# A 1-core transformer kernel: norms as products with a diagonal, and ScalarE's weight split ahead of the exponentials in attention

## The chip, the cores and the metric

The kernel runs on one NeuronCore of one Trainium2 chip. The metric is device time in microseconds (us) of one launch, lower is better. All activations stay in on-chip memory (SBUF), and 468 MB of fp32 weights stream in once through a ring of three tiles of 1 MB each.

## The reference

Two blocks of two layers each on x of 256 tokens by 1024 features, all fp32. What matters here is that every sublayer begins with an RMS norm of x:

```python
def rms_norm(x, g):
    y = x * lax.rsqrt(jnp.mean(x * x, axis=-1, keepdims=True) + RMS_EPS)
    return y * g

def first_block(x, c, ...):              # per layer
    mod = (silu(c) @ ada_w[layer] + ada_b[layer]).reshape(B, 3, 3, D)
    h = modulate_pre(x, g[0, 0], mod[:, 0, 0], mod[:, 0, 1])   # norm, * (1 + scale) + shift
    x = gated_post_add(x, swiglu_ffn(h, ...), ...)
    h = modulate_pre(x, ...)
    y = short_conv_mixer(h, ...)         # layer 0; layer 1: nsa_mixer (attention)
    x = gated_post_add(x, y, ...)
    h = modulate_pre(x, ...); x = gated_post_add(x, swiglu_ffn(h, ...), ...)

def second_block(x, ...):                # per layer
    h = h + 0.5 * swiglu(rmsnorm(h, ffn1_norm))
    ... mixer on rmsnorm(h, mix_norm) ...
    h = h + 0.5 * swiglu(rmsnorm(h, ffn2_norm))
```

The attention of layer 1 (nsa_mixer) scores each of 16 heads against compressed, selected and window keys, takes softmaxes, mixes the values and multiplies by w_out.

## The kernel before

**Stages.** The kernel is a fixed list of stages (PLAN), and each engine runs its own program through them in that order: TensorE (PE), VectorE (DVE), ScalarE (ACT), GpSimd (POOL), and SyncE (SP), which only issues the weight DMAs. Semaphores tie them together. The stages are one opening norm, eleven norms ("norm"), seven FFNs after the opening one, a convolution mixer, the K/V projection, the attention ("nsa"), and two mixers of the second block.

**Weights.** A weight half (128 x 1024 fp32) lands in the ring. ScalarE copies it rounded to w_hi (function hi, called by advance), VectorE subtracts to get w_lo (function lo), and TensorE makes three products, high by high, high by low and low by high, in the fast fp32r format. There are three slots for split halves, so ScalarE's hi for a half waits until TensorE has used the half three before it. advance(n) means "split all halves up to number n now, at this place of the engine's program".

**A norm.** x lies with tokens on partitions: pieces 0 and 1 (512 features each) hold tokens 0 to 127 (t = 0), pieces 2 and 3 tokens 128 to 255 (t = 1). ScalarE squares the four pieces and sums each row (square), VectorE adds the sums and takes the reciprocal (inverse), ScalarE takes the root (root), which gives one factor per token in rs. Then x times rs goes into the buffer xs: ScalarE makes the two pieces of t = 0, VectorE those of t = 1 (second_scaled). TensorE turns xs by 128 x 128 transposes, 16 per norm, in the order pieces 0, 2, 1, 3 (turn). The turned chunks j = 0 to 7 (128 features x 256 tokens) lie in PSUM. ScalarE makes the high part of h from them (parts_of_h), in two instructions per chunk where there is a shift and scale, and VectorE the low part. As soon as its 16 transposes are issued, TensorE goes on to the first weight tile (first_tile, 48 matmuls of 256 columns), in which each chunk k waits for the low part of h. In front of the transposes TensorE runs 8 to 18 dummy products of 128 x 128 fp32 (keep_clock; the one before the attention runs the products of compress too), so that its clock does not fall while x is being finished.

Six of the eleven norms, those of the second block, have no shift (st.mod is None, "plain" below). The other five ("modulated") have one. The opening norm (open_norm, open_turn) has no work in front of it.

**Attention.** After the projections the stage runs 16 steps s, one for each pair of heads (s // 2) and half of the tokens (s % 2). In step s ScalarE takes the high part of the output of step s - 1 (high), copies the turned probabilities (copy), runs four exponentials for step s + 2 (exps) and splits at most one weight half (advance). TensorE turns the probabilities of s (turned_), makes the scores of s + 2, multiplies the output of s - 1 by w_out (spread_half) and makes the output of s (values). VectorE takes the low part of the output (low), scales the probabilities of s + 1 (scaled), copies the second part (second_copy, odd s only) and adds the biases for s + 2 (biased). In odd steps TensorE can turn the second half of the probabilities only when ScalarE's copy has emptied the bank.

Of the kernel before, what the change touches and what calls it, by code (L numbers as in the profile page):

```python
# [336 lines left out]
def build(nc, consts_d, vecs_d, c_d, x_d, last_d, cmp_d, lora_d, weights_d, row_d, out_d):  # L337
    with ExitStack() as ctx:
# [118 lines left out]
        xs = carve(23296 - 2048, 4, 512)  # L457
# [136 lines left out]
        def _(pe):  # L594
# [24 lines left out]
            def turn(st):  # L619
# [6 lines left out]
                for o in range(2):  # L626
                    for t in range(2):
                        pe.wait_ge(x_scaled[t], 2 * st.turn + o + 1)
                        for j in range(4 * o, 4 * o + 4):
                            ins = nc.tensor.transpose(chunk(st, j)[:, t * P:(t + 1) * P],  # L630
                                                      xs[:, 2 * t + o, j % 4 * P:(j % 4 + 1) * P], K("ident"))
                            if t == 1:
                                ins.then_inc(turned, 1)

            def open_turn(st):

                pe.wait_ge(consts_landed, 16)
                for o in range(2):
                    for t in range(2):
                        pe.wait_ge(x_scaled[t], o + 1)  # L640
                        for j in range(4 * o, 4 * o + 4):
                            ins = nc.tensor.transpose(half(j // 2, j % 2)[:, t * P:(t + 1) * P],
                                                      xs[:, 2 * t + o, j % 4 * P:(j % 4 + 1) * P], K("ident"))
# [767 lines left out]
        def _(act):  # L1411
# [49 lines left out]
            def norm(st):  # L1461
# [6 lines left out]
                for t in range(2):  # L1468
                    root(st, t)
                    if t == 0:  # L1470
                        act.wait_ge(root_ready, 2 * st.norm + 1)
                    fn(xs[:, t, :], piece(x, t), ACT.Identity, scale=rs[:, 0:1]).then_inc(x_scaled[0], 1)
                parts_of_h(st)

            def open_norm(st):
# [6 lines left out]
                for t in range(2):  # L1482
                    act.wait_ge(root_ready, t + 1)
                    for o in range(2):
                        fn(xs[:, 2 * t + o, :], piece(x, 2 * t + o), ACT.Identity, scale=rs[:, t:t + 1]).then_inc(x_scaled[t], 1)
# [152 lines left out]
            def nsa(st):  # L1638
# [38 lines left out]
                for s in range(16):  # L1677
                    if s:
                        high(s - 1)
                    copy(s)  # L1680
                    if s < 14:
# [3 lines left out]
                    if s < 2:  # L1685
                        advance(st.half + 11 + s)
                    elif s % 2 == 0:
                        advance(st.half + 12 + s // 2)
# [362 lines left out]
        def _(dve):  # L2051
# [140 lines left out]
            def second_scaled(st):  # L2192

                dve.wait_ge(root_ready, 2 * st.norm + 2)
                for o in range(2):
                    ts_(xs[:, 2 + o, :], piece(x, 2 + o), rs[:, 1:2], None, ALU.mult).then_inc(x_scaled[1], 1)

            def norm(st):
# [5 lines left out]
                second_scaled(st)  # L2204
# [998 lines left out]
```

## Time and profile before

| | |
|---|---|
| time, median of 3 runs | 2425.17 us (2424.66 to 2427.56) |
| the profiled execution | 2423.72 us, its span 2421.9 us |
| granted clock of TensorE, mean | 0.991 of 2.4 GHz |
| busy | PE 96%, DVE 72%, ACT 53%, POOL 1% |
| DMA | 480.66 MB, 198 GB/s over the span |

The span is the time from the first to the last instruction, and the run's time holds about 1.8 us more. TensorE is near saturation on average, but the average runs over stages with different limits: in the FFNs of the second block it does not stop, in the attention and around the norms it waits for others.

### The profile page before, as it was taken

To read this page: it belongs to the slowest core of one execution; us is meant where nothing else is said; L and a number is where in the kernel's file an instruction comes from. 1 tells how busy PE (TensorE), PEld (TensorE's weight loads), DVE (VectorE), ACT (ScalarE), POOL (GpSimd) and SP (SyncE) were. 2 spreads that over 40 slices of the span, in tenths; PEclk is the share of its full clock that TensorE was granted. 3 is DMA by queue.
4 is the path that set the end of the run, shared out by engine and by line. 5 is a ranking of instruction groups with operands and counts; after the bars stand their busy time and mean duration, and the time that the engine had idled before them with its cause. 6 is when DMAs were issued, how large, how long until landed. Compare 5 with 4: busy or idle time off the path is not lost.

```text
span 2421.9 us, 44959 instructions
## 1 busy us (share of the span) xinstructions
PE 2316.7 (96%) x16696; PEld 2056.8 (85%) x16696; DVE 1751.8 (72%) x2806; ACT 1278.8 (53%) x1953; POOL 12.2 (1%) x28
## 2 busy tenths in 40 slices
PE   7999899999999889999999999999999999999998
PEld 7888878888888768888889898888888888988887
DVE  6888888888988767766667675666676675757666
ACT  5445454454445556446446573654454475536444
POOL 0000000000000000000000000000000000000000
PEclk9999999999999999999999999999999999999999
DMA  8886978867997315754555441455555543405553
GB/s 328 276 297 229 322 271 288 296 209 283 323 312 273 114 53 172 239 197 157 190 190 175 133 145 48 157 187 187 190 174 190 190 163 125 148 23 174 198 190 124
DMA packets 130437, 480.66 MB, mean 198 GB/s; under 512 B 14608, under 2 KB 14784, under 8 KB 129776
## 3 DMA queue, kind: packets, MB, share of 16 engines
q1 hardware_dynamic: 128448, 467.62, 57.1%
q0 software_dynamic: 1840, 10.93, 1.2%
q8 instruction: 110, 1.80, 0.3%
q14 instruction: 39, 0.32, 0.0%
HBM read 477.41 MB, written 1.07 MB: 198 GB/s over the span
## 4 chain that ended last, share of the span: by engine, by line
PE 76%; DVE 9%; ACT 8%; issue 5%; DMA 2%; SPq 0%; DVEq 0%; ACTq 0%
PE bank L601 74%; ACT work L1413 3%; ACT w_hi L1413 2%; DVE w_lo L2062 2%; DMA ring<-weights 2%; ACT sq L1413 1%; DVE y L2096 1%; PE bank L630 1%; ACT L1413 1%; ACT h_split L1413 1%; PE bank L1227 0%; DVE work L2486 0%; DVE y L2618 0%; DVE work L2413 0%; DVE y L2254 0%
## 5 line engine op out<-in xcount | busy, mean ns | idle before, releaser
L601 PE MATMUL bank<-h_split,w_hi 128*128 128x256 f32 (+1 forms) x5344 | 1157.5, 337 | 30.1 <-DVE w_lo L2062 12.7
L2062 DVE TENSOR_TENSOR w_lo<-ring,w_hi 128x1024 fp32r<-128x1024 f32 x715 | 871.3, 1222 | 371.6 <-ACT w_hi L1413 370.5
L1413 ACT ACTIVATE w_hi<-ring 128x1024 fp32r<-128x1024 f32 x726 | 765.4, 1057 | 630.9 <-PE bank L601 539.9
L601 PEld LDWEIGHTS bank<-h_split,w_hi 128*128 128x128 f32 x5344 | 906.9, 192 | 124.2 <-issue 21.4
L601 PE MATMUL bank<-h_split,w_lo 128*128 128x256 f32 x3896 | 756.8, 284 | 0.1
L601 PEld LDWEIGHTS bank<-h_split,w_lo 128*128 128x128 f32 x3896 | 616.5, 192 | 24.3 <-DVE w_lo L2062 0.5
L1413 ACT ACTIVATE work<-bank 128x512 f32<-128x512 f32 (+1 forms) x266 | 154.8, 586 | 330.3 <-PE bank L601 300.7
L601 PE MATMUL bank<-w_hi,act_hi 128*128 128x512 f32 x704 | 275.5, 391 | 0.2
L601 PE MATMUL bank<-w_lo,act_hi 128*128 128x512 f32 x704 | 274.9, 391 | 0.0
L601 PE MATMUL bank<-w_hi,act_lo 128*128 128x512 f32 x704 | 274.0, 389 | 0.0
L2096 DVE CUSTOM_DVE_ANT_0 y<-ring,v_first 128x1024 f32<-128x1024 f32 x160 | 189.2, 1219 | 1.2 <-DMA ring<-weights 1.2
L2285 DVE TENSOR_TENSOR work<-work,bank 128x512 f32<-128x512 f32 x153 | 105.0, 686 | 112.5 <-ACT work L1413 112.3
L601 PEld LDWEIGHTS bank<-w_hi,act_lo 128*128 128x128 f32 x704 | 132.2, 188 | 28.2
L601 PEld LDWEIGHTS bank<-w_hi,act_hi 128*128 128x128 f32 x704 | 132.5, 188 | 26.2 <-issue 0.9
L601 PEld LDWEIGHTS bank<-w_lo,act_hi 128*128 128x128 f32 x704 | 132.5, 188 | 24.2
L601 PE MATMUL bank<-w_hi,h_split 128*128 128x512 f32 x352 | 116.9, 400 | 7.1 <-DVE w_lo L2062 2.6
L601 PE MATMUL bank<-work 64*64 64x64 f32 (+9 forms) x2452 | 107.9, 249 | 7.7 <-issue 1.8
L601 PEld LDWEIGHTS bank<-work 64*64 64x64 f32 (+6 forms) x2452 | 85.1, 140 | 28.2 <-issue 15.8
L1413 ACT ACTIVATE work<-work 128x256 f32<-128x256 f32 (+5 forms) x125 | 60.3, 503 | 63.7 <-DVE work L2486 34.3
L601 PEld LDWEIGHTS bank<-w_hi,h_split 128*128 128x128 f32 x352 | 66.6, 189 | 25.6 <-DVE h_split L2510 4.2
L1413 ACT ACTIVATE silu_t<-work 128x256 f32<-128x256 f32 x153 | 62.6, 409 | 35.7 <-DVE work L2285 35.7
L601 PE MATMUL bank<-w_lo,h_split 128*128 128x512 f32 x176 | 69.3, 394 | 0.0
(226 smaller groups left out, 1557.0 us busy)
## 6 DMA issues: line engine op xcount, KB each, us to landing
ring<-weights SPq DMA_DIRECT2D x886, 512.0 KB, 4.9
work<-cmp POOLq DMA_DIRECT2D x1, 4096.0 KB, 15.0
sq<-rows POOLq DMA_DIRECT2D x6, 512.0 KB, 7.1
work<-lora POOLq DMA_DIRECT2D x2, 1024.0 KB, 5.1
x<-x_in SPq DMA_DIRECT2D x1, 1024.0 KB, 5.6
out<-y SPq DMA_DIRECT2D x2, 512.0 KB, 2.6
const_sb<-consts POOLq DMA_DIRECT2D x1, 726.0 KB, 7.8
v_first<-c_in SPq DMA_DIRECT2D x1, 512.0 KB, 3.6
```

The source lines that it names most:

```text
L601: return nc.tensor.matmul(out, lhsT, rhs, start=start, stop=stop, skip_group_check=skip)
L630: ins = nc.tensor.transpose(chunk(st, j)[:, t * P:(t + 1) * P], xs[:, 2 * t + o, j % 4 * P:(j % 4 + 1) * P], K("ident"))
L1413: return nc.scalar.activation(out, in_, f, bias=bias, scale=scale, **kw)
L2062: tt(w_lo[q % SLOTS][:, :], ring[n % RING][:, c * HALF:(c + 1) * HALF], w_hi[q % SLOTS][:, :].bitcast(F32), ALU.subtract).then_inc(halves_ ...
L2096: ins = nc.vector.tensor_tensor_reduce(out=y[:, g * D:(g + 1) * D], in0=w[:, g, :], in1=cond[:, :], scale=1.0, scalar=0.0, op0=ALU.mult, o ...
L2285: tt(summed[:, hh % 2], corr[:, hh % 2], both_banks(hh)[:, :, 0], ALU.add).then_inc(sides_summed, 1)
```

## The change

Norms: x is no longer multiplied by rs ahead of the turn. ScalarE multiplies the 128 x 128 identity by rs instead, which gives a diagonal matrix of 128 x 128 for each t, and TensorE multiplies the unscaled piece of x by it, an fp32 product in place of a transpose, with the piece of x as the stationary operand. VectorE's second_scaled is gone. Attention: ScalarE's split of a weight half moves from the end of the even steps (and of step 1) to odd steps, behind copy and in front of exps.

```diff
@@ turn and open_turn (TensorE)
-                        pe.wait_ge(x_scaled[t], 2 * st.turn + o + 1)
+                        pe.wait_ge(x_scaled[t], st.turn + 1)
                         for j in range(4 * o, 4 * o + 4):
-                            ins = nc.tensor.transpose(chunk(st, j)[:, t * P:(t + 1) * P],
-                                                      xs[:, 2 * t + o, j % 4 * P:(j % 4 + 1) * P], K("ident"))
+                            ins = mm(chunk(st, j)[:, t * P:(t + 1) * P], piece(x, 2 * t + o)[:, j % 4 * P:(j % 4 + 1) * P],
+                                     diagonal[:, t, :], True, True)
...
@@ norm and open_norm (ScalarE)
                 for t in range(2):
                     root(st, t)
-                    if t == 0:
-                        act.wait_ge(root_ready, 2 * st.norm + 1)
-                    fn(xs[:, t, :], piece(x, t), ACT.Identity, scale=rs[:, 0:1]).then_inc(x_scaled[0], 1)
+                    diagonal_of(st, t)
                 parts_of_h(st)
+
+            def diagonal_of(st, t):
+
+                act.wait_ge(root_ready, 2 * st.norm + t + 1)
+                fn(diagonal[:, t, :], K("ident"), ACT.Identity, scale=rs[:, t:t + 1]).then_inc(x_scaled[t], 1)
...
@@ nsa (ScalarE)
                     copy(s)
+                    if s % 2:
+                        advance(st.half + 12 + s // 2)
                     if s < 14:
                         exps(s + 2)
                     if s == 14:
                         root_table()
-                    if s < 2:
-                        advance(st.half + 11 + s)
-                    elif s % 2 == 0:
-                        advance(st.half + 12 + s // 2)
+                    if s == 0:
+                        advance(st.half + 11)
...
@@ norm (VectorE)
                 inverse(st, 1)
-                second_scaled(st)
                 lo_part(st.half + 1, 1)
```

TensorE's program in front of a norm of the second block, difference of the two. const_sb is the constant identity, work holds the buffer xs before and the diagonal now, and the first row is keep_clock.

```order
 L601 MATMUL bank<-const_sb 128x128 x10
-L630 MATMUL bank<-const_sb,work 128x128 x16
+L601 MATMUL bank<-work,x 128x128 x16
 L601 MATMUL bank<-h_split,w_hi 128x256 x2
 L601 MATMUL bank<-h_split,w_lo 128x256
```

The 16 instructions stay in their place, and their kind and operands change.

ScalarE's program in a modulated norm, from the last squares on. small holds the sums and the roots (rs).

```order
 L1413 ACTIVATE sq,small<-x 128x512 x4
 L1413 ACTIVATE small<-small 128x1
-L1413 ACTIVATE work<-x,small 128x512
-L1413 ACTIVATE small<-small 128x1
-L1413 ACTIVATE work<-x,small 128x512
+L1413 ACTIVATE work<-const_sb,small 128x128
+L1413 ACTIVATE small<-small 128x1
+L1413 ACTIVATE work<-const_sb,small 128x128
 L1413 ACTIVATE y<-bank,mods,pre_gain 128x256
 L1413 ACTIVATE h_split<-y 128x256
```

Two instructions of 512 columns become two of 128 columns, and the second now serves t = 1.

ScalarE's program in the attention, two steps of it. h_split<-bank is high, work<-bank 128x512 is copy, work<-work is exps (128x128 for an even step, 128x256 for an odd one), and w_hi<-ring is the split. Before:

```order
440 L1413 ACTIVATE work<-work 128x128 x4
441 L1413 ACTIVATE w_hi<-ring 128x1024
442 L1413 ACTIVATE h_split<-bank 128x128
443 L1413 ACTIVATE work<-bank 128x512
444 L1413 ACTIVATE work<-work 128x256 x4
```

Now:

```order
442 L1413 ACTIVATE work<-work 128x128 x4
443 L1413 ACTIVATE h_split<-bank 128x128
444 L1413 ACTIVATE work<-bank 128x512
445 L1413 ACTIVATE w_hi<-ring 128x1024
446 L1413 ACTIVATE work<-work 128x256 x4
```

The split has moved behind high and copy of the odd step, in front of its exponentials.

## Rows read from the trace of the kernel before

**Rows 1.** The page, part 4: the chain that ended last, by engine

```profile
PE 76%; DVE 9%; ACT 8%; issue 5%; DMA 2%; SPq 0%; DVEq 0%; ACTq 0%
```

**Rows 2.** Groups by form, PE: busy us, mean ns of one, then idle before

```profile
L601 PE MATMUL bank<-const_sb 128*128 128x128 f32 x296 | 34.8, 275 | 0.0
L630 PE MATMUL bank<-const_sb,work 128*128 128x128 f32 x176 | 25.7, 303 | 14.0 <-ACT work L1413 14.0
```

**Rows 3.** Groups by form, ACT

```profile
L1413 ACT ACTIVATE work<-x,small 128x512 f32<-128x512 f32 x26 | 18.3, 715 | 0.4
...
L1413 ACT ACTIVATE work<-work 128x128 f32<-128x128 f32 x40 | 14.8, 371 | 14.9 <-DVE work L2486 14.9
```

**Rows 4.** Timeline, a plain norm: start, length, engine, instruction, [idle before, releaser]

```profile
1295.91 2.40 PE L601 MATMUL bank<-const_sb 128*128 128x128 f32 x20
...
1298.06 0.72 ACT L1413 ACTIVATE work<-x,small 128x512 f32<-128x512 f32 x1
...
1298.93 2.05 PE L630 MATMUL bank<-const_sb,work 128*128 128x128 f32 x16 [0.62 <-ACT work L1413]
...
1300.96 0.47 PE L601 MATMUL bank<-h_split,w_hi 128*128 128x256 f32 x2
```

**Rows 5.** The chain that ended last, in order of time: start, length, what

```profile
218.03 6.41 PE bank L601 x48
...
873.84 0.95 ACT w_hi L1413
...
1300.98 5.97 PE bank L601 x48
...
1574.28 177.89 PE bank L601 x976
```

**Rows 6.** Timeline, two modulated norms

```profile
785.32 1.97 PE L630 MATMUL bank<-const_sb,work 128*128 128x128 f32 x16
...
916.08 2.05 PE L630 MATMUL bank<-const_sb,work 128*128 128x128 f32 x16 [2.12 <-ACT work L1413]
...
918.67 0.47 PE L601 MATMUL bank<-h_split,w_hi 128*128 128x256 f32 x2 [0.54 <-DVE h_split L2231]
...
923.57 0.50 PE L601 MATMUL bank<-h_split,w_hi 128*128 128x256 f32 x2 [0.34 <-DVE h_split L2233]
```

**Rows 7.** Timeline, PE: three norms' transposes, and what follows the second's first tile

```profile
215.01 3.02 PE L630 MATMUL bank<-const_sb,work 128*128 128x128 f32 x16 [2.52 <-ACT work L1413]
...
1109.28 3.00 PE L630 MATMUL bank<-const_sb,work 128*128 128x128 f32 x16 [2.51 <-ACT work L1413]
...
1118.52 2.00 PE L601 MATMUL bank<-h_split,w_hi 128*128 128x512 f32 x8
...
2228.91 2.05 PE L630 MATMUL bank<-const_sb,work 128*128 128x128 f32 x16 [0.24 <-ACT work L1413]
```

**Rows 8.** A stretch: length, busy and (count) of each engine, granted clock, DMA, GB/s

```profile
217.00:219.00 2.00, 2.00 (x11) 2.00 (x10) 1.81 (x5) 1.97 (x5) 0.00 (x0) 0.50 0.59 164
```

**Rows 9.** Timeline, the opening

```profile
12.62 3.96 PE L642 MATMUL bank<-const_sb,work 128*128 128x128 f32 x16 [12.62 <-ACT work L1413]
...
19.87 0.58 PE L601 MATMUL bank<-h_split,w_hi 128*128 128x256 f32 x1 [3.29 <-DVE h_split L2142]
...
24.52 0.52 PE L601 MATMUL bank<-h_split,w_hi 128*128 128x256 f32 x2
```

**Rows 10.** Timeline, attention

```profile
837.29 1.51 PE L601 MATMUL bank<-work 128*64 128x128 f32 x18
...
838.68 1.04 ACT L1413 ACTIVATE w_hi<-ring 128x1024 fp32r<-128x1024 f32 x1
...
874.85 0.58 ACT L1413 ACTIVATE work<-bank 128x512 f32<-128x512 f32 x1
...
875.57 0.63 PE L877 MATMUL bank<-const_sb,work 128*128 128x128 f32 x4 [1.15 <-DVE work L2501]
...
877.64 0.51 ACT L1413 ACTIVATE work<-work 128x256 f32<-128x256 f32 x1 [2.21 <-DVE work L2486]
```

More of the change, by code:

```diff
@@ L454, in build @@
         BESIDE = [Engines(steps, f"beside{l}") for l in range(2)]
-        xs = carve(23296 - 2048, 4, 512)
+        diagonal = carve(23296 - 2048, 2, P)
         x_t, opened_silu, opened = (carve(4096 + 2048 * i, 8, TOK) for i in range(3))
@@ L639, in open_turn @@
                     for t in range(2):
-                        pe.wait_ge(x_scaled[t], o + 1)
+                        pe.wait_ge(x_scaled[t], 1)
                         for j in range(4 * o, 4 * o + 4):
-                            ins = nc.tensor.transpose(half(j // 2, j % 2)[:, t * P:(t + 1) * P],
-                                                      xs[:, 2 * t + o, j % 4 * P:(j % 4 + 1) * P], K("ident"))
+                            ins = mm(half(j // 2, j % 2)[:, t * P:(t + 1) * P], piece(x, 2 * t + o)[:, j % 4 * P:(j % 4 + 1) * P],
+                                     diagonal[:, t, :], True, True)
                             if t == 1:
@@ L1481, in open_norm @@
                     root(st, t)
[L1482 to L1485, printed above, removed]
+                    diagonal_of(st, t)
                 for b in range(4):
@@ L2190, in inverse @@
                 nc.vector.reciprocal(ms[:, t:t + 1], ms[:, t:t + 1]).then_inc(inv_ready, 1)
[L2192 to L2196, printed above, removed]
             def norm(st):
```

## The prediction

> **What bounds the kernel now.** I read the page's chain of the work that ended last first: three quarters of it are TensorE [rows 1]. So an edit on TensorE can cost its full length, and an edit on another engine pays only where that engine is on the chain. Then I read the chain in order of time at the places of the change [rows 5]. In an FFN of the second block it is one stretch of 976 matmuls in 177.89 us, without a gap. In a plain norm it goes from the transposes straight into the first tile (48 matmuls, 5.97 us). In the attention it passes through ScalarE's w_hi, 0.95 us at a time.
>
> Then the timelines. In the plain norm at 1298 [rows 4] ScalarE's first scaled piece starts at 1298.06 and lasts 0.72. TensorE, idle for 0.62, begins its transposes at 1298.93, and the first tile starts at 1300.96, 2.03 later, with no wait for h. In the modulated norm at 916 [rows 6] TensorE waits 2.12 ahead of the transposes, again 0.54 for the first part of h and 0.34 at chunk 6. There ScalarE and VectorE are the slower ones. In the opening [rows 9] the transposes take 3.96 us, to 16.6, and TensorE then stands for 3.29. In the attention, TensorE idles 1.15 ahead of the second turn of an odd step [rows 10].
>
> **The norms: the start.** The ScalarE instruction that TensorE waits for shrinks from 512 to 128 columns. The first takes 0.715. The trace has no scaled copy of 128 columns; the nearest row is an exponential of that size, 0.371 on average [rows 3]. So the products can start 0.3 to 0.4 sooner, and I take 0.33. Instructions of 1 column take about 0.2, so a gain over 0.5 is excluded. The second diagonal, one root later, is ready before TensorE has finished the first eight records. VectorE loses two instructions, which nobody waits for now: it has the second half of w_lo done before TensorE asks.
>
> **The norms: the product.** This is the main term. The trace of before has fp32 products of the same size: keep_clock. There were 148 of them in the program and the row counts 296 records [rows 2], so one product is two records, while the 176 transposes are 176 records. Twenty records last 2.40 us [rows 4]. The last one's own length is 0.275 [rows 2], so they follow each other every (2.40 - 0.275) / 19 = 0.112 us. Sixteen products are 32 records, 3.58 us, and with the 0.14 that lies between the last transpose's slot and the next matmul before, about 3.7 us against 2.03. That is +1.7 us on TensorE for each norm, +1.35 after the earlier start. From below, if loading x as weights hides as well as loading the constant does, it is 1.55; from above, at the mean pace of the transposes (0.127 each, twice) 4.06, so +2.0.
>
> The Trainium skill speaks harder against this edit: "TensorE: Matmul & The Clock Gate", in the terms of its introduction, says that transpose mode is four times faster for fp32, and "FP8 and Floating Point Precision" counts four passes for a true fp32 product. By four times a transpose's 0.127 a product would be 0.51 and a norm +6.1 us. This trace shows 0.224 for a product of this size, so I go by the row, and the rule is a rival below.
>
> **Plain norms, six.** Nothing hides the term, since TensorE has no idle time from the transposes to the end of the first tile and the chain runs through both. Three have 0.6 of idle in front, where the 0.33 fits: 3 x 1.35. Two (1572 and 2228; the second stands for both, [rows 7]) follow keep_clock with only 0.24 of idle: 2 x 1.45. The one at 1109 needs a word on the clock. There the gap in front was 2.51, the transposes took 3.00, and the wide matmuls behind the first tile come at 1118.52, 9.24 after the start [rows 7], against 8.02 at 1298 (1306.95 - 1298.93, [rows 4, 5]). So 1.2 us were lost to the clock. The norm at 215 has a gap of 2.52 and transposes of 3.02 in the same way [rows 7] (the one at 523 is like it), and behind them the granted clock is 0.50, the 1.2 GHz level [rows 8]. The gap of 2.12 at 916 kept 2.4 GHz (16 transposes in 2.05). The change shortens the three gaps by 0.33 to about 2.18, close to the one that kept it, so I take it that they keep it: 8.02 + 1.35 - 9.24 = +0.1. Sum of the plain norms: 4.05 + 2.9 + 0.1 = +7.1.
>
> **Modulated norms, five.** The first turned chunk is complete after 10 records (1.12) where it was after 5 transposes (0.6), so it comes 0.2 later even with the earlier start, and ScalarE's and VectorE's chain slips by 0.2. TensorE slips by 1.7 - 0.33, of which the waits of 0.54 and 0.34 [rows 6] and some small ones between take 1.1: +0.3 each at 330 and 916. At 785 the transposes follow compress without idle time, so the start doesn't move: +0.7. At 215 the first tile ended 224.44 - 215.01 = 9.43 after the start [rows 5, 7], 0.5 more than the 8.95 of the norm at 916 (its last 12 records, 1.46, start at 923.57). Kept clock gives that back: -0.1 there and at 523. Sum: +1.1.
>
> **The opening.** TensorE has done nothing before, and I take it to be at the lower level, as it is at 19.87 [rows 9]. 32 records at twice 0.112 are 7.2 us if the clock stays low. They start 0.8 sooner (11.8), because only one root and one diagonal stand in front. All low, they end near 19.0 against 16.6: +2.4. But the stretch of work from 19.87 ran low for only 4.65 us: the pairs of records last 0.63 until then, and the one at 24.52 is the first at the upper level, with 0.52 [rows 9]. With a rise that long after 11.8 the last third runs at 0.112 and the end is near 17.7: +1.1. I take +1.3, nearer to the measured 4.65. Behind it stand ScalarE's last copy, its first w_hi, VectorE's w_lo and then TensorE, which has no idle time to absorb it.
>
> **The attention.** The chain shows the split six times as 0.95 us between the exponentials of an even step and high/copy of the next odd step (843.85 to 893.84; one row stands for them, [rows 5]). It also held up high at step 2: values were done at 838.80 (1.51 after 837.29), and high started 0.8 later, behind the split of 838.68 [rows 10]. Moved, it lies between copy (done at 875.43) and the exponentials at 877.64, for which ScalarE waits 2.21 [rows 10], so it is hidden with more than 1 us to spare. What is late next: TensorE's second turn needs copy, but also its own scores, done 1.15 before it starts; so 0.2 of idle remain. VectorE's low then comes 0.3 after its w_lo ends. Halves keep their slots: each is split one step later, still a step before VectorE wants it. The pair of steps goes from 10.0 to 9.05 us. Sum: 6 x 0.95 + 0.8 - 0.1 = -6.4. The last moved split (step 15) lies in front of a wait of 3.6 and costs nothing. Bounds: -6.7, and -4.5 if in half of the pairs TensorE's 0.2 is not enough.
>
> **Sum.** +7.1 + 1.1 + 1.3 - 6.4 = +3.1 us on a profiled 2423.72 (span 2421.9), which lies 1.5 below the median of the runs; so about 2428.3 as a median. A change within 0.2% (4.9 us) is about what this measurement can't tell from none.
>
> **Rivals.**
> - *The clock falls in spite of the shorter gap* (slower). At 215, 523 and 1109 TensorE goes to 1.2 GHz shortly after the products start. Then some 15 of the 32 records take double, and each of these norms costs 1.6 to 1.9 more than in my sum, together +5.1: 2433.4. For it: 2.18 lies between 2.12 (kept) and 2.51 (fell). It decides when the gap that the chip tolerates is under 2.18. Chance 0.18.
> - *A product costs no more than a transpose* (faster). Then each plain norm gives 0.3 back, the three low stretches 2.2, and the sum is -6.4 - 6: 2412.8. Against it stands the pair of records per product [rows 2]. It is decided by whether the page counts 384 or 192 records. Chance 0.04.
> - *Products keep the clock up where transposes don't.* Should the opening's products lift it by 16, and the low 4.65 us from 19.87 vanish too, 24 matmuls take 2.4 less, some of it lost to DMA, which is near full there: -2 on my sum, 2426.3. Against it: the idle 3.3 behind them stays. Chance 0.12. The Trainium skill, "TensorE: Matmul & The Clock Gate", section on PE-mode transpose, says that transposes do not count as busy for the clock in the way matmuls do. By that rule this case, and the kept clock at the three norms, would be likelier. The trace neither shows nor excludes it.
> - *The attention gains little*, because another wait takes the split's place (biased waits for the scores, or the copy for the first turn): -2 for -6.4, 2432.7. Against it are the 1.15 and 2.21 of idle. Chance 0.06.
> - *Four transposes' worth per product*: 4.4 more in eleven norms, 9 in the opening, near 2486. The 0.224 speaks against it. Chance 0.01.
> - My forecast: 0.59, its own range 2425.5 to 2430.5. A sixth of it lies beyond +0.2%.
>
> **Numbers.** Slower by over 0.2% (above 2430.0): 0.18 x 0.9 + 0.06 x 0.8 + 0.01 + 0.59 x 0.18 = 0.33. Faster by over 0.2% (below 2420.3): 0.04, and 0.02 for what I don't see. The rest, 0.61, is within. The range for 8 in 10 goes from 2424.5 (the opening's clock, or smaller products) to 2433.0 (the clock rival).
>
> **What would show it.** 384 records of the products with x, every 0.112 us at full clock. Plain norms: from the first product to the first tile 3.7 us, and 1.35 more from the squares to the end of the tile. Granted clock 1.0 behind the products at 215, 523 and 1109, and their gaps near 2.2. The opening: TensorE's first fp32r matmul at 21.2 (20.9 to 22.1). Attention: pairs of steps of 9.05 us, no w_hi on the chain between exponentials and high, TensorE's idle ahead of the second turn near 0.2. The prediction is wrong if products with x as weights are paced otherwise than the constant's, if the clock behaves in another way around the norms, or if the attention's pairs stay at 10.

## The result, and the profile after

The changed kernel takes 1.0027 times as long as before in its first measurement (95% interval 1.0018 to 1.0035; ten runs of each, medians 2432.36 and 2427.29 us), and 1.0023 (1.0013 to 1.0032) when measured again as e8. By the ratios that is 5.6 to 6.6 us. I had forecast +3.1, within 0.2%. The range up to 2433.0 holds the median of 2432.36; the call "no change that can be told" was wrong, it is a slowdown of about 0.25%.

The profiled execution took 2428.3 us (span 2426.5), 4.6 over that of before. The page of the changed kernel, chain and the group of the new products:

```profile
PE 77%; DVE 9%; ACT 7%; issue 4%; DMA 2%; SPq 0%; DVEq 0%; ACTq 0%
...
L601 PE MATMUL bank<-work,x 128*128 128x128 f32 x384 | 47.3, 283 | 22.9 <-ACT work L1413 22.9
```

192 products are 384 records, as against one record per transpose [rows 2]. ScalarE's share of the chain has gone from 8 to 7%, TensorE's from 76 to 77 [rows 1]. The timeline of the plain norm that answers to [rows 4]:

```profile
1292.55 2.40 PE L601 MATMUL bank<-const_sb 128*128 128x128 f32 x20
...
1294.71 0.40 ACT L1413 ACTIVATE work<-const_sb,small 128x128 f32<-128x128 f32 x1
...
1295.25 3.81 PE L601 MATMUL bank<-work,x 128*128 128x128 f32 x32 [0.30 <-ACT work L1413]
...
1298.82 0.48 PE L601 MATMUL bank<-h_split,w_hi 128*128 128x256 f32 x2
```

The diagonal takes 0.40 where the scaled piece took 0.72, so the idle time in front went from 0.62 to 0.30. The 32 records then take (3.81 - 0.28) / 31 = 0.114 us each, and the first tile starts 3.57 behind the first of them, where it was 2.03: +1.54, less the 0.32 of the start, +1.22. The Trainium skill's factor of four for fp32 in transpose mode ("TensorE: Matmul & The Clock Gate", section "Terms") isn't borne out here: a product takes 0.228 us and a transpose took 0.127, a factor of 1.8.

The attention, timeline of the changed kernel in an odd step, and the chain through two pairs of steps:

```profile
873.43 0.58 ACT L1413 ACTIVATE work<-bank 128x512 f32<-128x512 f32 x1
...
873.90 1.05 ACT L1413 ACTIVATE w_hi<-ring 128x1024 fp32r<-128x1024 f32 x1
...
874.15 0.63 PE L877 MATMUL bank<-const_sb,work 128*128 128x128 f32 x4 [0.19 <-DVE work L2494]
...
876.22 0.51 ACT L1413 ACTIVATE work<-work 128x256 f32<-128x256 f32 x1 [1.27 <-DVE work L2479]
```

```profile
871.72 1.24 ACT work L1413 x6
...
874.15 0.64 PE bank L877 x4
...
880.77 1.23 ACT work L1413 x6
```

The split now lies in ScalarE's wait, of which 1.27 is left (2.21 in [rows 10]); TensorE's idle time ahead of the second turn fell from 1.15 to 0.19; a pair of steps takes 880.77 - 871.72 = 9.05.

To see where the rest went I set each trace against that of before at ScalarE's 51 table loads, which stand at the same places of the program, and read how far the later one is off and how much of it came in since the load before. The increments in us (e1 and so on are the experiments below; the columns from e10 to e14 keep transposes in the opening):

```
stretch                     after   e8    e2    e6  | e10    e1    e5   e14
opening, 7 to 52            +0.1  +0.2  +0.5  +0.6 | +0.3  +0.1  -0.3  +0.3
convolution, 203 to 341     +0.7  +2.0  +3.0  +2.4 | +2.5  +1.5  +0.7  +4.7
 granted clock there        1.00  0.98  0.96  0.98 | 0.96  0.96  0.96  0.94
norm at 785                 +0.6  +0.6  +0.6  +0.6 | +0.6  -0.0  -0.0  -0.0
attention, 801 to 900       -5.0  -5.0  +1.5  -4.9 | -5.0  -5.0  -6.6  -5.3
norm at 916                 +0.1  +0.1  +0.1  +0.1 | +0.1  -0.0  +0.0  +0.2
norm at 1109                -0.2  +1.5  -0.2  -0.1 | +0.0  -0.0  +1.5  -1.4
norm at 1298                +1.2  +1.2  +1.2  +0.0 | +0.0  +0.0  +1.2  +0.0
```

Five plain norms give +1.19 to +1.25 wherever they run single products of unscaled x. The attention reads -6.6 where TensorE's clock rises as early as in the trace of before (granted clock 1.00 over 824 to 828), and -5.0 where the low stretch ahead of the loop lasts on (0.56 over 824 to 828 in the changed kernel) and costs 1.5; that is there without the attention's change too (e2: +1.5), so the loop itself gives -6.6 in all. The norm at 1109 has two values, and the convolution anything from 0.7 to 4.7 whatever the norms do; its granted clock was 0.98 in the trace of before. The rest of each trace's offset comes in around 523 (-0.7 to +1.4) and in the mixers of the second block, which no edit touches (nothing or +1.5 to +2.6 ahead of 1360, -0.3 to +2.1 ahead of 1522, -2.6 to -0.5 ahead of 2179).

### The profile page after: what moved, and what is told of

Its sections match the earlier page's. It is cut to its first block, busy times and chain, and to the rows that moved or that the text cites. A ratio compares the mean times of both kernels' runs of the same rounds, so it can differ in the third digit from the quotient of the medians.

```text
span 2426.5 us, 45319 instructions
## 1 busy us (share of the span) xinstructions
PE 2329.0 (96%) x16888; PEld 2072.5 (85%) x16888; DVE 1742.9 (72%) x2784; ACT 1272.3 (52%) x1951; POOL 12.2 (1%) x28
## 4 chain that ended last, share of the span: by engine, by line
PE 77%; DVE 9%; ACT 7%; issue 4%; DMA 2%; SPq 0%; DVEq 0%; ACTq 0%
PE bank L601 76%; ACT work L1413 2%; DMA ring<-weights 2%; ACT w_hi L1413 2%; DVE w_lo L2062 2%; DVE y L2096 1%; ACT sq L1413 1%; ACT L1413 1%; PE bank L1227 0%; DVE work L2479 0%; DVE y L2611 0%; DVE work L2406 0%; DVE y L2247 0%; DVE work L2374 0%; DVE work L2599 0%
## 5 line engine op out<-in xcount | busy, mean ns | idle before, releaser
L601 PE MATMUL bank<-work,x 128*128 128x128 f32 x384 | 47.3, 283 | 22.9 <-ACT work L1413 22.9
```

Of the source, the lines that this page charges most:

```text
L601: return nc.tensor.matmul(out, lhsT, rhs, start=start, stop=stop, skip_group_check=skip)
```

## The experiments

**e1, the attention's part alone.** The norms stay as before.

```
 ScalarE, attention:
                     copy(s)
+                    if s % 2:
+                        advance(st.half + 12 + s // 2)
                     if s < 14:
                         exps(s + 2)
                     ...
-                    if s < 2:
-                        advance(st.half + 11 + s)
-                    elif s % 2 == 0:
-                        advance(st.half + 12 + s // 2)
+                    if s == 0:
+                        advance(st.half + 11)
```

> The kernel before with the attention part of the change alone; the norms keep scaled x and transposes. Theory A (the chain of waits of before and after, read side by side): the loop of 16 steps is 6.6 us shorter, pairs of steps take 9.05 instead of 10.0, nothing gives it back, ratio to before 0.9973. Rival B (part of the gain is lost behind the loop, at the post norm or in the DMA queue): ratio 0.9985 or more. If B holds, the interval excludes 0.9975.

0.9977 (0.9967 to 0.9987), and **e14**, the same kernel again, 0.9974 (0.9962 to 0.9986).

> The attention part alone once more, since every price of the norms is a difference to it, and nine runs carry it. Its loop shows -6.6 in every trace. Theory A (the first ratio of 0.9977 holds, and the norms cost 3 us more than their segments show): 0.9975 to 0.9980. Theory B (it was measured some 1 to 2 us too low or the loop's 6.6 passes whole): 0.9973 or less, and the sums of the segments fall further short. Theory C (it was measured too fast, and the missing 3 us are no more than that): 0.9983 or more.

The mean, 0.99755, is -5.9 us. It is near theory A of e1; either interval alone still reaches rival B's 0.9985, the two together (0.9968 to 0.9983) don't. For e14, 0.9974 lies between its theories A and B and can't tell them apart. The kernel beats before and the changed one, and it is the base for the prices below.

**e2, the norms' part alone.** The advances of the attention stay as before.

> The changed kernel with the attention's old order; only the norms are changed. Theory A: what the change costs is all in the norms, 10 to 13 us, ratio 1.0041 to 1.0054: six plain norms at 1.2 to 1.35, the opening and the modulated norms together 2, and 2 to 4 behind them, where TensorE waits for its instructions in the mixers. Rival B: the norms cost no more than their products, 7 to 9 us, ratio 1.0029 to 1.0037, and the rest of the difference of the two kernels is the scatter of single runs.

1.0056 (1.0043 to 1.0068): +13.6 us, a little over the 10 to 13 of A, which the interval holds. B is excluded. So the shortfall of my sum lies in the norms.

**e3, scaled x as before, but turned by a product with the identity** (in the opening too; with the attention's part).

```
-ins = nc.tensor.transpose(chunk(st, j)[...], xs[...], K("ident"))
+ins = mm(chunk(st, j)[...], xs[...], K("ident"), True, True)
```

> Attention as changed; norms with scaled x as before, by ScalarE and VectorE, but TensorE multiplies it by the identity in an fp32 product in place of the transpose. So it has the price of the product without the earlier start. Theory A: plain norms +1.7 each against before, 0.33 more than in the changed kernel; in all 12 norms 3 to 4 us slower than the changed kernel if the clock behaves the same. Theory A also says that the gap ahead of the norms at 215, 523 and 1109 is again 2.5 us and that it is the gap that brings the clock down: granted clock near 0.5 behind them, another 4 us. Rival C: products keep the clock up whatever the gap, so the granted clock stays at 1.0 there.

1.0057 (1.0045 to 1.007), some 20 us over e1, where the diagonals cost 12, and 7 to 8 over the changed kernel: theory A, 3 to 4 for the later start and some 4 for the clock. The plain norms give +1.54 to +1.57 each against +1.23. So the product is the price, and the shorter instruction on ScalarE gives 0.3 of it back per norm. The gaps at 215, 523 and 1109 are 2.52 and 2.51 again, and all three blocks lost the clock (5.19, 5.34 and 5.44 us). Rival C, that products keep the clock up whatever the gap, is excluded.

**e4, each product of the plain norms issued twice** (changed kernel, 96 products more).

> The changed kernel with each of the 16 products issued twice into the same place in the six plain norms. Theory A (TensorE has no idle time from the products to the end of the first tile): 96 more products at 0.224 us, 21.5 us slower than the changed kernel, 3.6 per plain norm. Rival D (part of the products' time lies beside the wait for the first parts of h): under 15 us.

1.0115 (1.0101 to 1.013), 21 to 22 us over the changed kernel for 21.5 expected: at the plain norms TensorE's time counts in full. It also shows that 192 more records on TensorE cost no more than their own time, to about 3 us: the number of instructions as such is not where the missing time went.

**e5 and e6, half of the norms each**, with the attention's part.

```
 PE, turn; ScalarE and VectorE alike:
+by_diagonal = lambda st: st.mod is None        # e5: plain norms
+by_diagonal = lambda st: st.mod is not None    # e6: modulated norms, and the opening
```

The opening of e6 (and of e9 below) isn't quite that of the changed kernel: ScalarE takes both roots first and then makes both diagonals, so that the products start at 12.40 and 12.38 where they start at 11.95, 0.4 us later. Their prices hold that much too much.

> The attention part as changed, and the six norms with a modulation of None by diagonals (192 of the 384 product records); the opening and the modulated norms stay as before (x scaled, transposed). What the traces show of these norms is +1.21 to +1.25 for five of them and -0.2 for the one at 1109, where the clock no longer falls: +6.0 in all, against -5.6 measured for the attention part alone. Theory A (what was measured beyond the norms' own segments, some 5 us, comes with the opening, the modulated norms and the DMA-bound stretch behind the opening): about before +0.4 us, ratio 1.0002. Theory B (it is spread over the program, half of it with these norms, through instruction fetch or through the clock): about before +3 us, ratio 1.0012 or more. Theory C (the excess comes with these norms): before +5 to +6 us, 1.0022.

> The attention part as changed, and the opening and the modulated norms by diagonals; the six plain norms stay as before. The modulated norms' segments show +0.6 at 785 and +0.1 at 916, the opening +0.2 behind 51 us. Theory A (the excess of some 5 us sits in these parts and in the DMA-bound stretch behind the opening): before +0 to +1 us, ratio 1.0001 to 1.0004. Theory B (half of it): before -2.5 us, ratio 0.999. Theory C (none of it): before -4.7 us, ratio 0.9981.

e5 1.0001 (0.9991 to 1.0011), e6 1.0003 (0.9994 to 1.0013). Against 0.9976 the plain norms cost 6.2 us, near their segments, and the other group 6.7, where I had 2.4. Both are theory A: most of the shortfall is in the opening and the modulated norms.

**e8, the changed kernel again**, for a second trace.

> The changed kernel once more, beside the other three on one chip, for a second trace of it and more runs. Theory A (the slowdown measured at first is the kernel's own): ratio 1.0021 to 1.0033. Theory B (part of it was the scatter of TensorE's clock over few runs): 1.0008 to 1.002, near the sum of its segments (-6.6 attention, +7.5 norms, +1 to +2 opening and convolution). In the trace, the norms and the attention loop should repeat within 0.1 us (+1.2 at each plain norm, -6.6 in the loop), and what differs from the first trace lies in stretches with a low clock or in the mixers' waits marked issue.

1.0023 (1.0013 to 1.0032) falls in theory A's range, though the interval reaches into B's: the slowdown is there again. And the second trace differs from the first at the norm at 1109. Timeline of PE there, first the changed kernel's first trace, then e8's:

```profile
1099.39 4.18 PE L601 MATMUL bank<-const_sb 128*128 128x128 f32 x36
1105.77 3.81 PE L601 MATMUL bank<-work,x 128*128 128x128 f32 x32 [2.19 <-ACT work L1413]
1109.33 0.48 PE L601 MATMUL bank<-h_split,w_hi 128*128 128x256 f32 x2
```

```profile
1101.02 4.18 PE L601 MATMUL bank<-const_sb 128*128 128x128 f32 x36
1107.39 5.44 PE L601 MATMUL bank<-work,x 128*128 128x128 f32 x32 [2.19 <-ACT work L1413]
1112.59 0.48 PE L601 MATMUL bank<-h_split,w_hi 128*128 128x256 f32 x2
```

The same program, the same gap of 2.19, and the block of products takes 3.81 or 5.44. The granted clock in e8, by stretches (the column behind the engines), is at the 1.2 GHz level there:

```profile
1108.00:1110.00 2.00, 2.00 (x12) 2.00 (x11) 0.00 (x0) 0.42 (x1) 0.00 (x0) 0.50 0.46 139
1110.00:1112.00 2.00, 2.00 (x15) 2.00 (x15) 1.77 (x4) 1.34 (x4) 0.00 (x0) 0.71 0.38 131
```

How much of that reaches the end of the first tile is read from ScalarE's split that waits for it. The timelines of the norm at 215, keeping products, block and that split, of the changed kernel (clock kept) and of e2 (lost):

```profile
208.49 4.18 PE L601 MATMUL bank<-const_sb 128*128 128x128 f32 x36
...
214.88 3.81 PE L601 MATMUL bank<-work,x 128*128 128x128 f32 x32 [2.20 <-ACT work L1413]
...
224.57 1.06 ACT L1413 ACTIVATE w_hi<-ring 128x1024 fp32r<-128x1024 f32 x1 [1.96 <-PE bank L601]
```

```profile
209.38 4.18 PE L601 MATMUL bank<-const_sb 128*128 128x128 f32 x36
...
215.76 5.44 PE L601 MATMUL bank<-work,x 128*128 128x128 f32 x32 [2.20 <-ACT work L1413]
...
227.05 1.06 ACT L1413 ACTIVATE w_hi<-ring 128x1024 fp32r<-128x1024 f32 x1 [2.60 <-PE bank L601]
```

From the first row to the last it is 16.08 (224.57 - 208.49) with the clock kept and 17.67 with it lost. In the trace of before, where the clock falls too (transposes of 3.02, [rows 7]), the same split comes at 224.51, 16.20 behind the keeping products' 208.31. Over all traces the distance at 215 and 523 is 15.98 to 16.00 with transposes and the clock kept and 16.20 to 16.36 with it lost, against 16.07 to 16.10 and 17.59 to 17.67 with products. So a lost clock costs 0.2 to 0.4 us at these two norms with transposes, where ScalarE and VectorE are the slower ones anyway, and 1.5 to 1.6 with products. At 1109, a plain norm, it costs 1.4 with transposes and 1.6 with products.

Over the traces of all kernels with single products of unscaled x at 215, 523 or 1109 and a gap of 2.19 or 2.20 there are 20 such blocks: 11 took 3.81 us, 9 took 5.37 to 5.44 (2 of 7 at 215, 3 of 7 at 523, 4 of 6 at 1109). With transposes and gaps of 2.51 or 2.52, 3 of 16 blocks kept their 2.05 and 13 took 2.58 to 3.51.

The gap that my forecast leaned on, the 2.12 at 916 that kept the clock in the trace of before, isn't a safe one either. The timeline of PE in e14, which has before's code at the norms at 330 and 916:

```profile
335.81 3.50 PE L630 MATMUL bank<-const_sb,work 128*128 128x128 f32 x16 [2.00 <-ACT work L1413]
...
915.73 3.35 PE L630 MATMUL bank<-const_sb,work 128*128 128x128 f32 x16 [2.12 <-ACT work L1413]
```

Over the traces with scaled x, gaps of 2.00 lost the clock in 4 of 6 and gaps of 2.12 in 1 of 6. With the diagonals these two gaps are 1.68 to 1.81, and none of 16 lost it.

**e7 and e11, more products to keep the clock up**, on top of e1.

```
-KEEP_BEFORE = {"post": 18, "half": 10, "resid": 10}
+KEEP_BEFORE = {"post": 24, "half": 16, "resid": 16}    # e7
+KEEP_BEFORE = {"post": 24, "half": 10, "resid": 10}    # e11
```

> The attention part as changed, the norms as before, and six more of the products that keep TensorE's clock up ahead of each of ten norms (24, 16 and 16 in place of 18, 10 and 10): 1.34 us more each in gaps of 2.00 to 2.52 us, so that none is left over 1.2 us. 120 more records of PE. Theory A (the clock falls at the norms at 215, 523 and 1109 because of gaps of 2.5 us, and costs 1.3 to 1.9 us at each): 4 us faster than the attention part alone, ratio to before 0.9960. Theory B (more instructions on PE cost time elsewhere, 5 us for the change's 192): the gain of 4 us less about 3, ratio 0.9973. Theory C (the clock falls at these norms whatever the gap): ratio 0.9977 as for the attention part alone, with granted clocks under 0.8 in the stretches behind these gaps.

e7: 0.9981 (0.9972 to 0.999), none of the expected gain. The trace shows why. The timeline of PE at 1109 and at the plain norm behind it:

```profile
1103.81 2.05 PE L630 MATMUL bank<-const_sb,work 128*128 128x128 f32 x16 [1.17 <-ACT work L1413]
...
1289.05 3.74 PE L601 MATMUL bank<-const_sb 128*128 128x128 f32 x32
1292.62 1.91 PE L630 MATMUL bank<-const_sb,work 128*128 128x128 f32 x16
```

With a gap of 1.17 the clock stays up, and the norm at 1109 gains 1.4. Those at 215 and 523 gain only 0.2 and 0.4 (16.00 for 16.20 and 16.36); the 1.3 that e7's trace gains between 512 and 602 goes with a low stretch near 595 that before has and e7 hasn't (granted clock over 590 to 600: 0.83 and 1.00). In e11 below it is there (0.83), and the gain over the same stretch is 0.1. But the other plain norms had only 0.24 and 0.62 of idle time [rows 4, 7]; 1.34 us more of keeping products overfill it, and each loses 0.4 to 0.8, 2.8 in all. My expectation had overlooked that the gaps of 2 us and more are those behind a post: five norms, at 215, 330, 523, 916 and 1109.

> The attention part as changed, the norms as before, and six more products that keep the clock up only ahead of the norms behind a post (at 215, 523 and 1109: 24 for 18), where the gap is 2.5 us; the others, with gaps of 0.24 and 0.62 us, keep their ten. With six more everywhere the norms at 523 and 1109 gained 1.3 and 1.4 us and the five plain ones lost 0.4 to 0.8 each, 2.8 in all. Theory A (the gain is the clock's alone): 2.7 us faster than the attention part alone, ratio to before 0.9966. Theory B (the time comes back in later stretches): 0.9977.

e11: 0.9967 (0.9954 to 0.998), nearest to theory A, though the interval just holds B's 0.9977 as well; by its ratio it is the fastest kernel of this study, 8 us faster than before. In its trace the three blocks of transposes take 2.05. Against what the text above expected, the edit acts at all five norms behind a post, so at 330 and 916 too (gaps of 0.67 and 0.78 there, clock kept).

**e9 and e10, the opening alone and the modulated norms alone**, with the attention's part.

> The attention part as changed, and only the opening's 32 transposes by diagonals (products of unscaled x); all other norms as before. The opening and the modulated norms together cost 6 us at equal clocks (6.4 by the means), where their own segments show 2.4. Theory A (the delay comes in at the opening: everything up to the norm at 330 hangs on transfers, so what starts late there stays late): about 4 us over the attention part alone, ratio to before 0.9993. Theory B (the opening costs the 0.5 us that its segment shows): 0.9979. Theory C (it comes with the scatter of the DMA-bound stretch 203 to 340 and not with any edit): 0.9977 to 0.998 here, and the same in the run of the modulated norms.

> The attention part as changed, and only the modulated norms (at 215, 330, 523, 785 and 916) by diagonals; the opening and the plain norms as before. Theory A (the delay comes in at the opening): 1.1 to 2 us over the attention part alone, ratio to before 0.9984. Theory B (these norms bring it, those at 215 and 330 through the convolution's transfers): 5 us over it, ratio 0.9997. In the trace the norm at 785 should cost 0.6 and that at 916 0.1, as in every kernel with diagonals there.

(The opening has 16 transposes, not 32; the products are 32 records.) e9 0.9992 (0.9982 to 1.0002), e10 0.999 (0.9982 to 0.9999): 4.0 and 3.5 us over the base. e9 is its theory A, and B and C lie outside its interval. e10 falls between its two theories, and its interval holds both. By the middle values each part brings some. In the trace of e9 the opening is 2.5 us late (0.4 of it the order of roots and diagonals); the other single-product openings of unscaled x are 0.1 to 1.0 late, and 2.7 in e12. The timeline of PE in the changed kernel, then in e9:

```profile
11.95 5.34 PE L601 MATMUL bank<-work,x 128*128 128x128 f32 x32 [11.95 <-ACT work L1413]
20.56 0.50 PE L601 MATMUL bank<-h_split,w_hi 128*128 128x256 f32 x2 [3.27 <-DVE h_split L2142]
...
22.14 0.63 PE L601 MATMUL bank<-h_split,w_hi 128*128 128x256 f32 x2
...
25.34 0.44 PE L601 MATMUL bank<-h_split,w_hi 128*128 128x256 f32 x2
```

```profile
12.38 6.35 PE L603 MATMUL bank<-work,x 128*128 128x128 f32 x32 [12.38 <-ACT work L1422]
22.00 0.80 PE L603 MATMUL bank<-h_split,w_hi 128*128 128x256 f32 x2 [3.27 <-DVE h_split L2157]
...
27.93 0.42 PE L603 MATMUL bank<-h_split,w_hi 128*128 128x256 f32 x2
```

**e12 and e13, the modulated norms' products twice, the opening's products twice** (changed kernel).

> The changed kernel with each product of the five modulated norms issued twice into the same bank: 80 products more, 3.58 us on PE at each norm, 17.9 in all. Theory A (a delay of these norms costs what it is, as it does at the plain norms, where the same edit gave 21.3 for 21.5): ratio to before 1.0023 + 0.0074 = 1.0097. Theory B (the delays at 215 and 330 are multiplied by the transfers of the convolution between them, which would explain 3 us that the segments of the modulated norms don't show): 22 us or more over the changed kernel, ratio 1.0114 or more. Theory C (the convolution waits for its transfers anyway and hides the delay of 215): 14.3 us or less, ratio 1.0082 or less.

> The changed kernel with each of the opening's 16 products issued twice: 32 records more, 4 to 5 us on PE at the opening, where the traces show 5.34 to 6.35 us for 32 records. Theory A (what starts late at the opening stays late, at its own size): 4 to 5 us over the changed kernel, ratio to before 1.0043. Theory B (the opening's delay is multiplied by the transfers behind it): 8 us or more, ratio 1.0056 or more. Theory C (the weights' transfers bound the stretch up to 215 and hide most of it): 2 us or less, ratio 1.0031 or less. The offset against before at 51.65 and at 203.44 in the trace tells A from C, that at 340.81 tells B.

e12 1.0089 (1.0075 to 1.0102), e13 1.0048 (1.0034 to 1.0062): 15 to 16 us over the changed kernel for 17.9 of TensorE's time, and 5 to 6 for 4 to 5. e12 lies between A and C, whose bound the interval holds, and excludes B: the modulated norms' delays aren't multiplied. e13 excludes C; its interval holds A and just B's 1.0056, but in its trace the offset against before is +4.1 at 51.65, +4.6 at 203.44 and +4.2 at 340.81, which is A's sign: the opening's delay stays at its own size.

**e15, the changed kernel with 24 for 18 keeping products behind a post.**

> The changed kernel, with 24 for 18 products that keep the clock up ahead of the norms behind a post (215, 523 and 1109): their gaps go from 2.19 us to about 0.85. In the seven traces of kernels with products there, with a gap of 2.19 or 2.20 us, the block of 32 records took either 3.81 us (clock kept) or 5.37 to 5.44 us (fallen), about as often the one as the other. Theory A (this coin is what the modulated norms and the one at 1109 cost beyond my sum): all three blocks at 3.81 us, the first wide matmul at 9.95 us behind the start of the keeping products, and 2 to 3 us faster than the changed kernel, ratio to before 1.0013. Theory B (the clock has no part in it): 1.0023 as the changed kernel.

1.0008 (0.9999 to 1.0017), where the changed kernel had 1.0023 and 1.0027. All three blocks are at 3.81; timeline of PE:

```profile
216.65 3.81 PE L601 MATMUL bank<-work,x 128*128 128x128 f32 x32 [0.86 <-ACT work L1413]
...
528.98 3.81 PE L601 MATMUL bank<-work,x 128*128 128x128 f32 x32 [0.86 <-ACT work L1413]
...
1111.70 3.81 PE L601 MATMUL bank<-work,x 128*128 128x128 f32 x32 [0.85 <-ACT work L1413]
```

The edit also acts at the other two norms behind a post:

```profile
335.67 3.81 PE L601 MATMUL bank<-work,x 128*128 128x128 f32 x32 [0.34 <-ACT work L1413]
...
918.39 3.81 PE L601 MATMUL bank<-work,x 128*128 128x128 f32 x32 [0.46 <-ACT work L1413]
```

There the clock was kept without it too (3.81 in every trace with single products of unscaled x), so nothing is to be gained there. So the clock at the norms at 215, 523 and 1109 is a cause, shown by an edit of the changed kernel itself; theory B's 1.0023 lies outside the interval. The gain by the ratios is 3.6 to 4.6 us, good to about 3; the 2 to 3 expected is well within that. The trace shows the three kept blocks and not the gain: its execution was the slowest of the eleven.

## Why the prediction came out as it did

In us; the runs' column is the ratio against the base of 0.99755 (that base itself for the attention, e5, e10 and e9 for the others), times 2426, each good to about 3:

```
term              forecast   traces                                         runs
attention           -6.4     -6.6                                           -5.9
plain norms         +7.1     5 x 1.23, and -0.2 or +1.5 at 1109: 6.0 to 7.6  +6.2
modulated norms     +1.1     0.4 with the clock kept at 215 and 523,         +3.5
                             3.5 with it lost at both
opening             +1.3     +0.1 to +2.7, mean 1.0 of eight traces          +4.0
whole kernel        +3.1                                                     +5.6 to +6.6
```

The four parts of the last column add up to 7.8, within their errors of what the whole kernel costs.

**The attention** was right in place and size: pairs of 9.05, the split hidden, 0.2 left ahead of the second turn.

**The product** was right in kind and a little too dear: two records at 0.114 for my 0.112, the first tile 3.57 behind the first product for my 3.7, and 1.23 per plain norm for my 1.35 to 1.45.

**The step that failed** is "The change shortens the three gaps by 0.33 to about 2.18, close to the one that kept it, so I take it that they keep it". The gaps came out at 2.19 and 2.20, and they don't keep it safely. "The one that kept it" was one execution's 2.12; over the traces that gap lost the clock once in six and the shorter one of 2.00 four times in six. Where the clock was kept, the sums that hang on it are right: 16.08 against 16.20 at 215, which is my -0.1; 16.09 against 16.36 at 523; -0.2 for +0.1 at 1109. (At 215 I had a kept clock give back 0.5; it gives 0.2, and the product takes 0.1 where I had 0.3 to 0.4. The -0.1 was right because the two errors cancel.) But nine of twenty blocks lost it, and then the split at 215 comes at 17.67 and that at 523 at 17.59 or 17.67, +1.2 to +1.5 on before, and the norm at 1109 costs +1.5. I had put this as one way or the other for all three norms (the rival at 2433.4, chance 0.18, 1.6 to 1.9 each); it is a coin at each, of 1.6 us.

e15 shows it to be a cause. Its 3.6 to 4.6 us are good to about 3; by the share of the traces, 9 in 20, it would be 3 x 0.45 x 1.6 = 2.2. That is as much as my other terms had too much: with the clock kept everywhere the terms as traced add up to 0.8 (-6.6 + 6.0 + 0.4 + 1.0) and not to 3.1. So it is luck that the forecast isn't further off, and that the median of 2432.36 lies in the range; the cause of a slowdown of this size wasn't in my sum.

The two traces of the changed kernel lie 4.1 and 2.8 us under the medians of their own runs (2428.3 and 2428.26), with a mean granted clock of 0.993 where the others had mostly 0.988 to 0.991; so the runs without a trace may well have lost it more often. The mean granted clock of all runs points the same way: 0.9904 over the 21 of the changed kernel, 0.9907 over 95 of before, 0.9920 over the 11 of e15. One loss takes 0.0007 off it (e8, 0.72 over 1106 to 1112), and code with before's transposes lost 13 of 16, so a changed kernel that kept all three would lie near e15 and not at before. How many it lost can't be read from this, since the means of before alone go from 0.9902 to 0.9913 between measurements. So its share of the miss is argued, not shown.

**The other modulated norms** were sized well: +0.6 for 0.7 at 785, +0.1 for 0.3 at 916 and at 330.

**The opening** was right in its mechanism (the clock rises in the course of the products, as their pace shows; first fp32r matmul at 20.56 to 22.00 for my 20.9 to 22.1). Its size scatters from trace to trace, mean 1.0 (0.9 without the later start in e6 and e9), while e9 says 4 us, with an error of 3 and 0.4 of it from that start.

Place by place, with the mean over the traces with products less the mean over those with transposes, the traces give -6.6 for the attention, 6.1 for five plain norms and 1.2 for that at 1109, 1.6 for the modulated ones and 1.0 for the opening: +3.3, where the runs say 5.6 to 6.6. With the clock lost at all three norms in every run it would be about 5.9. **Open** stay 2 to 3 us, at the edge of what these intervals can tell, with the opening and the modulated norms (e9 and e10 give 7.5 together, e6, which has both, 6.7, the traces 2.6). That the transfers behind them multiply a delay is excluded for the modulated norms by e12; for the opening it is only the trace of e13 that speaks against it.

The convolution (203 to 341, DMA at 0.87 to 1.00 over 240 to 320) takes up to 4.7 us more from trace to trace, with transposes too (e14): the largest scatter of this kernel, which hides the norms at 215 and 330 in any one trace. It goes in part with the granted clock over that stretch (the second line of it in the table): with diagonals +0.7 at 1.00, +2.0 and +2.4 at 0.98, +2.5 and +3.0 at 0.96; with transposes 0.0 at 0.98 (before), +0.1 at 0.99 (e9), +0.7 and +1.5 at 0.96, +4.7 at 0.94. At a like clock the traces with diagonals tend to lie 1 to 2 above the others, which may be a part of what is open; e13 (1.00, -0.4) doesn't fit, and no run tests it.

Of the other rivals, those of a dear and of a cheap product fell by the 0.114 and by the page's count, that of a small gain in the attention by the 0.19 and 1.27, and "products keep the clock up where transposes don't" was half right: in the opening they mostly lifted it (last section), at the norms they didn't hold it (e3, 0 of 3 at a gap of 2.5).

## What to carry to other kernels

A gap that kept the clock in one trace isn't a safe one: give it a chance of its own at each place, and price the loss by the work that follows it (here 1.6 us where 32 product records follow; with 16 transposes 1.4 at the plain norm and 0.2 to 0.4 where ScalarE was slower anyway). One trace can show all coins falling one way; where a term rests on the clock, read the same place in several executions before it goes into a sum. If a gap is filled with matmuls that keep the clock up, fill only the gaps that have the room: six more products gained 1.4 us at the plain norm with 2.5 us idle and lost 0.4 to 0.8 where 0.24 to 0.62 were. And an instruction that disappears from an engine with idle time (VectorE's second scaling) pays for nothing that is added to the one that bounds the kernel.

## What the runs showed of the hardware

- **Loss of the clock depends on more than the gap.** Same code and same gap of TensorE: 2.19 to 2.20 us kept 2.4 GHz in 11 of 20 blocks, 2.51 to 2.52 in 3 of 16 with transposes and 0 of 3 with products (e3); 2.12 kept it in 5 of 6 and 2.00 in 2 of 6. At 1.68 to 1.81 none of 16 blocks lost it, and at 0.34 to 1.18 none of 15 (e7, e11, e15). At 2.00 to 2.20 one trace says little.
- **In the opening products raised the clock where transposes didn't.** The rows of granted clock say 1.00 up to about 20 even where the matmuls are slow (before, 10 to 25), so the level at the start is read from the lengths. In all seven traces whose opening has transposes, the first pair of fp32r matmuls behind the idle 3.3 us lasts 0.79 or 0.80. With products it lasts 0.50 or 0.51 in eight of ten, and 0.79 or 0.80 in e9 and e12, where the 32 records themselves took 6.15 or more and the granted clock goes down in the idle time ahead of the first pair (0.57 over 21 to 22 in e9, 0.64 over 20 to 21 in e12). In three of the eight it falls again near 22 (0.63 a pair, until about 25). The Trainium skill, "TensorE: Matmul & The Clock Gate", section on PE-mode transpose, says that transposes don't count as busy for the clock as matmuls do; here the traces agree as far as they go: the blocks of products that raised it were also longer, 5.15 to 5.90 us (9.61 in e13) against 3.77 to 3.96, and no run tells the kind of work from its length. It pays for a part of what the product adds there: with single products and x unscaled the opening is 0.1 to 1.0 us late where the clock is up at the first pair, and 2.5 to 2.7 where it isn't.
- **An fp32 product of 128 columns** is two records of 0.114 us at 2.4 GHz with x as the stationary operand, and of 0.112 with the constant.
